# The front of a two-layer trunk kernel: a modulation unit, a mean and two head tiles in another order

## The chip, the cores and the metric

The kernel runs on one core of one Trainium2 chip. The metric is the device time of one execution in microseconds; the time before is the median of three runs. Five engines work side by side, each on its own queue of instructions in program order: PE (TensorE), ACT (ScalarE), DVE (VectorE), POOL (GpSimd) and SP (SyncE, which here only issues transfers). They meet at semaphores, and all of these waits are written out by hand.

## The reference, cut to what matters

Two layers of a diffusion trunk, each a SwiGLU feed-forward part, a token mixer and a second feed-forward part. 512 latent tokens and 256 context tokens of width 1024 go through the same weights. Ahead of each part the input is normalised and modulated, with columns that come from a vector c (or c_ctx for the context):

```
mod_x = (silu(c) @ w_mod[l] + b_mod[l]).reshape(1, 9, 1, d)
def sandwich_in(h, m, sub, p):
    return rms_norm(h, p['norm_pre'][sub]) * (1 + m[:, 3 * sub + 1]) + m[:, 3 * sub]
def swiglu(h, wg, wu, wd):
    return (silu(h @ wg) * (h @ wu)) @ wd
```

The change concerns the start of layer 0: the first two of the nine modulation vectors (shift and scale of part 0), the root mean square of the input, and the first tiles of `h @ wg` and `h @ wu`.

## The kernel before, in words

All tokens lie feature-major, 128 features to a partition tile, and are worked on in two halves of 384 tokens (n = 0 and 1; half 0 has 256 context and 128 latent tokens). A product is made of three matmuls per 128 rows of weights: every fp32 operand is split into a high and a low part, and `three` (L2326 to L2328) adds high x high, high x low and low x high. A weight tile (`raw`, 4 buffers) is split by ACT (`w_hi`, L1074, high part) and by DVE (`w_lo`, L1608) or POOL (L941, for tiles 0 and 1 only), into one of two buffers `wsp`.

The front of the program, up to the first feed-forward part, does this:

- SP issues the constants, the context, x, and then 16 tiles of w_mod of 512 KB each, four for each of four modulation units (L821 to L825), into 6 buffers. From tile 6 on each waits until PE has used the buffer: tile m waits for `mod0_used` of m - 5, so tiles 14 and 15 wait for the first two quarters of unit 2. Behind tile 15 on the same queue stand the weight tiles (`load_tile`, L675 to L679, two transfers each); the first four of them wait for nothing.
- PE turns x (L2944). Unit u of the modulation is `mod_first(u)` (L2367 to L2376): 32 small matmuls, 64 rows of the profile, a quarter for each tile. ACT evacuates it (`mod0_evac`, L1574), PE turns it (`mod0_turn`, L2385), DVE puts it in place (`mod0_place`, L2282). Units 0 and 1 are the shift, 2 and 3 the scale. When units are in place, DVE's `columns` makes the shift columns (i = 1, L1673) or the scale columns (i = 0, an addition on L1675 and a product on L1677).
- ACT squares x (`square`, L1114, 8 tiles for each half; from the fifth on, each waits for a sum that frees its buffer), and POOL adds the squares (L855). PE forms the `mean` of a half (L2346), ACT takes the `root` (L1122), DVE the reciprocal (`inv_root`, L1685), and PE spreads it over the partitions (`spread`, L2363). The first square of half 1 writes the sums of half 0, and so waits for the mean of half 0.
- PE turns the rows of the small vectors (`turn_rows`, L2930), two in flight; DVE copies them (`rows_evac`, L2277).
- Then the head: for each pair of the 8 input tiles of a half, DVE multiplies by the root and the scale (`pre`, L1707), ACT adds the shift and rounds (`high`, L1129), DVE makes the low part (L1714). PE runs the four head tiles of half 0 (`lead`, `head`, L2457 to L2482), tile 0 waiting for each input tile, then tiles 1, 2, 3. Inside tile 0 stand the mean of half 1 (ahead of k = 3) and its spread (ahead of k = 7).

The step lists FIRST (L325) fix what ACT, DVE and POOL do in the head, in that order: ACT splits weight tiles 0 and 1 ahead of everything else, POOL makes their low parts, and tile 2's split stands behind the first pair of half 1.

Of the kernel before, what the change touches and what calls it, by code (L numbers as in the profile page):

```python
# [32 lines left out]
P = 128  # L33
D = 1024
KD = D // P
# [127 lines left out]
HEAD = 4  # L163
# [118 lines left out]
def first_tile0(l, sub): return mix_tile0(l) if sub == 1 else ffn_tile0(l, sub // 2)  # L282
# [110 lines left out]
NSQ = 4  # L393
# [74 lines left out]
def hybrid_backbone_kernel(nc, x, c, ctx_in, c_ctx, w_mod, b_mod, norm_pre, norm_post, ffn_w_gate, ffn_w_up,  # L468
# [3 lines left out]
    with stack:  # L472
# [585 lines left out]
        def _(act):  # L1058
# [57 lines left out]
            def root(l, sub, post, n):  # L1116

                nt = halves_of(l, sub, post)[n][1] // P
                e = MEAN_AT[l, sub, post, n]
                act.wait_ge(stat_mm, e + 1)  # L1120
                sums = ps[:, 6 + e % 2, HW:HW + nt]
                act.activation(sums, sums, ACT.Sqrt, bias=epsc).then_inc(std_done, 1)  # L1122
# [447 lines left out]
            def mod0_evac(u):  # L1570
                act.wait_ge(mod0_used, 4 * (u + 1))
                if u >= 2:
                    act.wait_ge(mod_tr, u - 1)
                act.activation(macc[:, u % 2, 0:P], ps[:, u % 2, 0:P], ACT.Copy).then_inc(mod0_out, 1)  # L1574
# [2 lines left out]
                square(0, 0, 0, 0, k)  # L1577
            mod0_evac(0)
            mod0_evac(1)
            root(0, 0, 0, 0)  # L1580
            for k in range(KD):
                square(0, 0, 0, 1, k)
                if k == KD - 2:
                    mod0_evac(2)
                    mod0_evac(3)
            for l in range(L):
                for sub in range(3):
                    steps(lead_steps(l, sub, "ACT"), (l, sub - 1) if sub else (l - 1, 2), (l, sub))
# [7 lines left out]
        def _(dve):  # L1596
# [65 lines left out]
            def columns(l, sub, i):  # L1662

                m, b = modL[l], vecA[:, l]
                part = (1, 0, 2)[i]
                dve.wait_ge(mod_sum, l * MOD_UNITS + 6 * sub + 2 * (part + 1))
                if i < 2 and (l, sub) != (0, 0):
                    dve.wait_ge(hlo_done, KD * pre_event(l, sub, 0))
                if i == 2 and (l, sub) != (0, 0):
                    dve.wait_ge(x_done, KD * post_event(l, sub, 0))  # L1670
                r = slice((3 * sub + part) * KD, (3 * sub + part + 1) * KD)
                if part == 0:
                    link(dve.tensor_tensor(gcol[:, 1], m[:, r], b[:, r].unsqueeze(2).broadcast_to([P, KD, 2]), ALU.add))  # L1673
                    return
                link(dve.tensor_tensor(colt[:], m[:, r], b[:, r].unsqueeze(2).broadcast_to([P, KD, 2]), ALU.add))  # L1675
                gain = b[:, (VA_PRE if part == 1 else VA_POST) + sub * KD:][:, 0:KD].unsqueeze(2).broadcast_to([P, KD, 2])
                link(dve.scalar_tensor_tensor(out=gcol[:, i], in0=colt[:],  # L1677
                                              scalar=1.0 if part == 1 else 1.0 if sub == 1 else 0.5, in1=gain,
                                              op0=ALU.add if part == 1 else ALU.mult, op1=ALU.mult))

            def inv_root(l, sub, post, n):
                nt = halves_of(l, sub, post)[n][1] // P
                e = MEAN_AT[l, sub, post, n]
                dve.wait_ge(std_done, e + 1)
                dve.reciprocal(inv[:, e % 2, 0:nt], ps[:, 6 + e % 2, HW:HW + nt]).then_inc(inv_done, 1)  # L1685
# [594 lines left out]
            def mod0_place(u):  # L2280
                dve.wait_ge(mod_tr, u + 1)
                dve.tensor_copy(modT[:, 4 * u:4 * u + 4],  # L2282
                                ps[:, 2 + u % 2, 0:P].rearrange("p (a b) -> p a b", b=32)[:, :, 0:2]
                                ).then_inc(mod_sum, 1)

            rows_evac(0)
            for i in range(2 * KD):
                dve.wait_ge(xtr, i + 1)
                n, k = i // KD, i % KD
                dve.tensor_copy(xT[:, k, n * HW:(n + 1) * HW], ps[:, 2 + i % 4, 0:HW]).then_inc(xev, 1)  # L2290
            inv_root(0, 0, 0, 0)
            mod0_place(0)
            for i in range(1, 2 * L):
                rows_evac(i)
            for u in range(1, MOD0):
                mod0_place(u)
            columns(0, 0, 0)
            columns(0, 0, 1)
            for l in range(L):
                for sub in range(3):  # L2300
                    steps(lead_steps(l, sub, "DVE"), (l, sub - 1) if sub else (l - 1, 2), (l, sub))
# [21 lines left out]
        def _(pe):  # L2323
# [9 lines left out]
            def mean(l, sub, post, n):  # L2333

                nt = halves_of(l, sub, post)[n][1] // P
                e = MEAN_AT[l, sub, post, n]
                if e >= 2:
                    rstd_used(*MEANS[e - 2])
                pe.wait_ge(acc_done, last_add(l, sub, post, n) + 1)
                sums = [acc[post]]  # L2340
                if paired(l, sub, post, n, KD - 1):
                    pe.wait_ge(pair_done, pairs_at(l, sub))
                    sums.append(pair2[0])
                for t in range(nt):
                    for m, s in enumerate(sums):
                        ins = pe.matmul(ps[:, 6 + e % 2, HW + t:HW + t + 1], s[:, t * P:(t + 1) * P], ones[:, 0:1],  # L2346
                                        start=m == 0, stop=m == len(sums) - 1)
                ins.then_inc(stat_mm, 1)
# [32 lines left out]
            def mod0_turn(u):  # L2381
                pe.wait_ge(mod0_out, u + 1)
                if u >= 2:
                    pe.wait_ge(mod_sum, u - 1)
                pe.transpose(ps[:, 2 + u % 2, 0:P], macc[:, u % 2, 0:P], ident).then_inc(mod_tr, 1)  # L2385
# [71 lines left out]
            def head(l, sub, n, k, ready):  # L2457
# [3 lines left out]
                pe.wait_ge(wlo_done, splits_before(t) + 1 + RAW)  # L2461
                output(HEAD_BANKS[n][k], t % 2, KD, a, w, normal, ready)

            def input_ready(l, sub, n):
                return lambda k: k < KD and pe.wait_ge(hlo_done, KD * pre_event(l, sub, n) + k + 1)

# [9 lines left out]

            def lead(hooks, prev, cur):

                for k in range(HEAD):
                    if k == 2 and cur != (0, 0):  # L2480
                        pe.wait_ge(yadd_done, last_down0(*prev) + DOWN_OUT + 2)
                    head(*cur, 0, k, small_steps(hooks, k, prev, cur, None if k else input_ready(*cur, 0)))  # L2482
# [469 lines left out]
            mod_first(1)  # L2952
            pe.wait_ge(xev, 2 * KD)
            mod0_turn(0)
            mean(0, 0, 0, 0)
            pe.wait_ge(vec_in, 16 * (11 * L - 8))
            for i in range(1, 2 * L):
                turn_rows(i)
            mod_first(2)
            mod0_turn(1)  # L2960
            spread(0, 0, 0, 0)
            mod_first(3)
            mod0_turn(2)
            mod0_turn(3)
            for l in range(L):
                for sub in range(3):
                    lead(lead_steps(l, sub, "PE"), (l, sub - 1) if sub else (l - 1, 2), (l, sub))
                    late = mixer(l) if sub == 1 else ffn(l, sub // 2)
                    last_pass(l, sub, late)
                    tail(tail_steps(l, sub, "PE"), (l, sub), after(l, sub))  # L2970
# [25 lines left out]
```

## Time and profile before

| what | value |
| --- | --- |
| median of 3 runs | 2900.89 us (2899.87 to 2901.56) |
| the profiled execution's own time | 2905.59 us |
| its span | 2903.7 us, 44761 instructions |
| busy share of the span | PE 95%, weight loads 91%, DVE 70%, ACT 38%, POOL 27% |
| moved by DMA | 332.25 MB, mean 114 GB/s |

PE is the matmul engine and PEld its weight loads, which overlap the matmuls. A row of a timeline has the start in us from the start of the span, the duration, the engine, the line, the operation, the tiles (written <- read) and their shapes, and how many such instructions follow each other; in brackets stands the idle time of the engine ahead of it and what ended that. Two rows of the profile can belong to one matmul of fp32 operands. PEclk is the granted clock of TensorE: 1.00 is 2.4 GHz and 0.50 is 1.2 GHz.

### The profile page before, as it was taken

The numbers are of one execution on the slowest core, as the hardware profiler recorded it, in microseconds if no ns is written. First come the engines' busy times: TensorE is split into PE (matmuls) and PEld (weight loads), VectorE is DVE, ScalarE is ACT, GpSimd is POOL, SyncE is SP. The second block draws the span as 40 slices with busy tenths as digits, with TensorE's granted clock in tenths as the row PEclk, the third lists the DMA queues.
The fourth block names the chain that finished last, engine by engine and source line by source line (L and its number), as shares of the span: only waits on it lengthen the run. The fifth ranks groups of instructions, "written<-read, shape, count | busy, mean of one in ns | idle before, by whom it ended". The sixth has DMA issues, their size and how long they took to land.

```text
span 2903.7 us, 44761 instructions
## 1 busy us (share of the span) xinstructions
PE 2766.2 (95%) x17136; PEld 2643.6 (91%) x17136; DVE 2025.4 (70%) x3474; ACT 1098.8 (38%) x1896; POOL 792.8 (27%) x609
## 2 busy tenths in 40 slices
PE   6999999999999899999999999999999998899998
PEld 5999999988878889999999999999988877899997
DVE  5876889667345778989886888889656447664334
ACT  3312324453353452324245333324444534522234
POOL 3700313240042275312225821313230023400002
PEclk8999999999999999999999999999999999999999
DMA  7454443451311352443434443443542412453333
GB/s 238 131 149 130 139 131 95 139 153 53 94 55 34 103 159 77 131 133 91 136 98 141 142 120 103 127 127 87 153 134 59 126 33 81 138 146 88 92 95 112
DMA packets 468351, 332.25 MB, mean 114 GB/s; under 512 B 36150, under 2 KB 419484, under 8 KB 467628
## 3 DMA queue, kind: packets, MB, share of 16 engines
q1 hardware_dynamic: 459568, 304.65, 36.7%
q10 hardware_dynamic: 8572, 24.74, 2.4%
q8 instruction: 137, 2.24, 0.3%
q14 instruction: 74, 0.61, 0.1%
HBM read 312.11 MB, written 17.22 MB: 113 GB/s over the span
## 4 chain that ended last, share of the span: by engine, by line
PE 73%; DVE 13%; issue 5%; ACT 5%; POOL 3%; DMA 2%; SPq 0%; ACTq 0%; DVEq 0%; POOLq 0%
PE ps L2326 22%; PE ps L2328 21%; PE ps L2327 21%; ACT wsp L1074 2%; DVE macc L1651 2%; DVE wsp L1608 2%; POOL scr L855 2%; PE ps L2794 2%; PE ps L2769 1%; PE ps L2770 1%; DVE hn L1714 1%; PE ps L2781 1%; ACT hn L1129 1%; PE ps L2393 1%; DMA raw<-in_ffn_w_gate 1%
## 5 line engine op out<-in xcount | busy, mean ns | idle before, releaser
L2326 PE MATMUL ps<-hn,wsp 128*128 128x384 f32 (+1 forms) x2400 | 781.3, 326 | 40.6 <-DVE hn L1714 23.0
L2327 PE MATMUL ps<-hn,wsp 128*128 128x384 f32 (+1 forms) x2400 | 772.5, 322 | 0.0
L2328 PE MATMUL ps<-hn,wsp 128*128 128x384 f32 (+1 forms) x2400 | 771.8, 322 | 0.0
L1608 DVE TENSOR_TENSOR wsp<-raw,wsp 128x1024 fp32r<-128x1024 f32 (+2 forms) x304 | 347.1, 1142 | 323.2 <-ACT wsp L1074 321.8
L2326 PEld LDWEIGHTS ps<-hn,wsp 128*128 128x128 f32 x2400 | 457.0, 190 | 58.7 <-issue 18.7
L1074 ACT ACTIVATE wsp<-raw 128x1024 fp32r<-128x1024 f32 (+2 forms) x344 | 325.0, 945 | 475.7 <-PE ps L2328 249.4
L2327 PEld LDWEIGHTS ps<-hn,wsp 128*128 128x128 f32 x2400 | 457.6, 191 | 0.0
L2328 PEld LDWEIGHTS ps<-hn,wsp 128*128 128x128 f32 x2400 | 457.2, 191 | 0.0
L2326 PE MATMUL ps<-aT,wsp 128*128 128x384 f32 (+1 forms) x1344 | 441.0, 328 | 15.4 <-DVE wsp L1608 5.6
L2328 PE MATMUL ps<-aT,wsp 128*128 128x384 f32 (+1 forms) x1344 | 435.4, 324 | 0.0
L2327 PE MATMUL ps<-aT,wsp 128*128 128x384 f32 (+1 forms) x1344 | 435.4, 324 | 0.0
L1651 DVE SCALAR_TENSOR_TENSOR macc<-modw,silc,macc 128x512 f32<-128x512 f32 x448 | 347.2, 834 | 0.0
L855 POOL TENSOR_TENSOR scr<-scr 128x384 f32<-128x384 f32 (+1 forms) x158 | 161.1, 1023 | 585.7 <-ACT scr L1114 576.7
L2326 PEld LDWEIGHTS ps<-aT,wsp 128*128 128x128 f32 x1344 | 254.4, 189 | 22.5 <-DVE wsp L1608 7.4
L2327 PEld LDWEIGHTS ps<-aT,wsp 128*128 128x128 f32 x1344 | 254.7, 190 | 0.0
L2328 PEld LDWEIGHTS ps<-aT,wsp 128*128 128x128 f32 x1344 | 254.7, 189 | 0.0
L923 POOL TENSOR_TENSOR wsum<-raw 128x512 f32<-128x512 f32 x46 | 62.7, 1362 | 608.6 <-DMA raw<-in_ffn_w_up 527.6
L1088 ACT ACTIVATE wsp<-raw 128x512 fp32r<-128x512 f32 x184 | 115.8, 630 | 212.9 <-PE ps L2328 185.3
L1619 DVE TENSOR_TENSOR wsp<-raw,wsp 128x512 fp32r<-128x512 f32 x184 | 157.8, 858 | 44.2 <-ACT wsp L1088 43.8
L1088 ACT ACTIVATE wsp<-wsum 128x512 fp32r<-128x512 f32 x138 | 86.9, 629 | 118.5 <-PE ps L2328 96.6
L2326 PE MATMUL ps<-tD,wsp 128*128 128x384 f32 x368 | 124.2, 338 | 0.5 <-DVE wsp L1619 0.5
L963 POOL TENSOR_TENSOR decay<-decay,cst 128x1536 f32<-128x1536 f32 (+1 forms) x8 | 25.9, 3232 | 361.0 <-DVE qrT L2083 361.0
(296 smaller groups left out, 4853.2 us busy)
## 6 DMA issues: line engine op xcount, KB each, us to landing
modw<-in_w_mod SPq DMA_DIRECT2D x144, 512.0 KB, 3.9
raw<-in_ffn_w_gate SPq DMA_DIRECT2D x188, 256.0 KB, 3.4
raw<-in_ffn_w_up SPq DMA_DIRECT2D x188, 256.0 KB, 4.1
raw<-in_ffn_w_down SPq DMA_DIRECT2D x96, 256.0 KB, 3.1
raw<-in_ffn_w_down SPq DMA_DIRECT2D x128, 192.0 KB, 2.7
raw<-in_w_in SPq DMA_DIRECT2D x96, 256.0 KB, 3.1
raw<-in_w_out SPq DMA_DIRECT2D x64, 256.0 KB, 3.2
spill<-xT ACTq DMA_DIRECT2D x4, 3072.0 KB, 10.1
```

The lines of the kernel that those rows point to most:

```text
L855: pool.tensor_tensor(acc[post][:, 0:w], acc[post][:, 0:w], sq2[i % NSQ][:, 0:w], ALU.add).then_inc(acc_done, 1)
L923: pool.tensor_tensor(wsum[:, 0], up[:, 0:W], up[:, W:2 * W], ALU.add).then_inc(wsum_done, 1)
L1074: act.activation(wsp[:, t % 2, 0, 0:width], raw[:, t % RAW, 0:width], ACT.Copy).then_inc(whi_done, 1)
L1088: act.activation(wsp[:, (t0 + z // 2) % 2, 0, z % 2 * W:(z % 2 + 1) * W], src, ACT.Copy).then_inc(whi_done, 1)
L1129: ins = act.activation(hn[:, 0, k, s:s + sw], tmp2[k % 2][:, s - a:s - a + sw], ACT.Identity, bias=gcol[:, 1, k, v:v + 1])
L1608: dve.tensor_tensor(wsp[:, t % 2, 1, 0:width], raw[:, t % RAW, 0:width], wsp[:, t % 2, 0, 0:width].bitcast(F32), ALU.subtract).then_inc(wl ...
L1619: dve.tensor_tensor(wsp[:, (t0 + z // 2) % 2, 1, at], src, wsp[:, (t0 + z // 2) % 2, 0, at].bitcast(F32), ALU.subtract).then_inc(wlo_done, 1)
L1651: ins = dve.scalar_tensor_tensor(out=macc[:, v], in0=w, scalar=silc[:, v, k:k + 1], in1=macc[:, v], op0=ALU.mult, op1=ALU.add)
L2326: pe.matmul(dst, w(0), x(0), start=first, stop=False)
L2327: pe.matmul(dst, w(0), x(1), start=False, stop=False)
L2328: return pe.matmul(dst, w(1), x(0), start=False, stop=last)
L2794: ins = pe.matmul(ps[:, 6 + i % 2, 0:VD], ptb[:, i % 2, s], va[:, s, h * VD:(h + 1) * VD], start=s == 0, stop=s == ns - 1)
```

## The change

On PE, `mod_first(2)` moves ahead of the mean of half 0, the turns of units 1 and 2 stand together ahead of the spread, and identity matmuls whose result nobody reads are put in: 4 ahead of the turn of unit 3 and 16 behind it (bank 7), and 4 between head tiles 1 and 2 (bank 4). Head tiles 0 and 1 of half 0 run side by side, two input tiles at a time. On ACT the root of half 0 moves behind four squares of half 1 and the evacuation of unit 2, and the evacuation of unit 3 behind all the squares. On DVE unit 0 is put in place ahead of the reciprocal, and the shift columns are made as soon as unit 1 is in place. SP's and POOL's programs are as before.

```diff
             mod0_evac(1)
-            root(0, 0, 0, 0)
             for k in range(KD):
                 square(0, 0, 0, 1, k)
-                if k == KD - 2:
+                if k == NSQ - 1:
                     mod0_evac(2)
-                    mod0_evac(3)
+                    root(0, 0, 0, 0)
+            mod0_evac(3)
...
+            mod0_place(0)
             inv_root(0, 0, 0, 0)
-            mod0_place(0)
             for i in range(1, 2 * L):
                 rows_evac(i)
-            for u in range(1, MOD0):
+            mod0_place(1)
+            columns(0, 0, 1)
+            for u in range(2, MOD0):
                 mod0_place(u)
             columns(0, 0, 0)
-            columns(0, 0, 1)
...
+            def warm(bank, count):
+                for _ in range(count):
+                    pe.matmul(ps[:, bank, 0:P], ident, ident, start=True, stop=True)
+            def head_pair(l, sub, n, ready, free):
+                t = first_tile0(l, sub) + HEAD * n
+                a, w = halves_of(l, sub, 0)[n]
+                for k in range(0, KD, 2):
+                    for i in range(2):
+                        if k == 0:
+                            pe.wait_ge(wlo_done, splits_before(t + i) + 1 + RAW)
...
+                        for kk in (k, k + 1):
+                            if i == 0:
+                                ready(kk)
+                            ins = three(ps[:, HEAD_BANKS[n][i], 0:w], weight((t + i) % 2, kk * P),
+                                        lambda p: normal(p, kk, a, w), kk == 0, kk == KD - 1)
+                        if k == KD - 2:
+                            ins.then_inc(unit_done, 1)
...
-                for k in range(HEAD):
+                if cur == (0, 0):
+                    head_pair(*cur, 0, small_steps(hooks, 0, prev, cur, input_ready(*cur, 0)), None)
+                    warm(HEAD_BANKS[0][2], 4)
+                for k in range(2 if cur == (0, 0) else 0, HEAD):
...
             mod0_turn(0)
+            mod_first(2)
             mean(0, 0, 0, 0)
             pe.wait_ge(vec_in, 16 * (11 * L - 8))
             for i in range(1, 2 * L):
                 turn_rows(i)
-            mod_first(2)
             mod0_turn(1)
+            mod0_turn(2)
             spread(0, 0, 0, 0)
             mod_first(3)
-            mod0_turn(2)
+            warm(7, 4)
             mod0_turn(3)
+            warm(7, 16)
```

## Rows read from the trace of the kernel before

**Rows 1.** The page's busy times: engine, busy us, share of the span, instructions.

```profile
PE 2766.2 (95%) x17136; PEld 2643.6 (91%) x17136; DVE 2025.4 (70%) x3474; ACT 1098.8 (38%) x1896; POOL 792.8 (27%) x609
```

**Rows 2.** The chain that ended last, from 0 to 130 us: start, us, what.

```profile
59.67 1.23 DVE wsp L1608
...
71.66 0.45 PE ps L2326
```

**Rows 3.** Busy time of each engine by stretch, with the clock, DMA share and GB/s.

```profile
core 0: us, PE busy (x) PEld busy (x) DVE busy (x) ACT busy (x) POOL busy (x), PEclk, DMA share, GB/s
26.00:28.00 2.00, 0.62 (x3) 0.62 (x4) 0.00 (x0) 1.15 (x1) 1.18 (x2) 0.67 1.03 385
...
33.40:33.60 0.20, 0.20 (x9) 0.04 (x2) 0.00 (x0) 0.00 (x0) 0.15 (x1) 0.76 1.05 410
...
42.00:44.00 2.00, 0.00 (x0) 0.00 (x0) 1.11 (x4) 2.00 (x5) 2.00 (x2) 0.50 0.88 229
...
56.00:58.00 2.00, 2.00 (x10) 2.00 (x10) 1.14 (x2) 0.48 (x1) 0.00 (x0) 0.65 0.00 0
```

**Rows 4.** SP's issue of w_mod tile 11, and that transfer's time from issue to landing.

```profile
23.49 0.45 SPq L825 DMA_DIRECT2D modw<-in_w_mod  x1
...
modw<-in_w_mod SPq DMA_DIRECT2D x1, 512.0 KB, 6.8
```

**Rows 5.** Timeline of PE, from 27 to 57 us.

```profile
27.38 1.44 PE L2346 MATMUL ps<-cst,scr 128*128 128x1 f32 x6 [1.61 <-POOL scr L855]
...
29.60 0.46 PE L2930 MATMUL ps<-cst,vstage 120*128 120x120 f32 x1 [0.19 <-DVE vecA L2277]
...
29.99 3.64 PE L2376 MATMUL ps<-modw,silz 128*32 128x128 f32 x64
...
33.73 0.83 PE L2363 MATMUL ps<-cst,inv 128*128 128x128 f32 x6
...
54.21 0.69 PE L2326 MATMUL ps<-hn,wsp 128*128 128x384 f32 x1 [0.63 <-DVE hn L1714]
...
55.34 1.48 PE L2363 MATMUL ps<-cst,inv 128*128 128x128 f32 x6
```

**Rows 6.** Timeline of ACT, from 25 to 43 us.

```profile
25.57 0.28 ACT L1574 ACTIVATE macc<-ps 128x128 f32<-128x128 f32 x1 [2.02 <-PE ps L2376]
25.87 1.28 ACT L1122 ACT_TABLE_LOAD   x1
...
28.86 0.24 ACT L1122 ACTIVATE ps<-ps,kc 128x3 f32<-128x3 f32 x1 [1.71 <-PE ps L2346]
29.02 2.62 ACT L1114 ACTIVATE scr<-xT 128x384 f32<-128x384 f32 x6
...
38.92 0.28 ACT L1574 ACTIVATE macc<-ps 128x128 f32<-128x128 f32 x1 [4.95 <-PE ps L2376]
...
41.78 1.06 ACT L1074 ACTIVATE wsp<-raw 128x1024 fp32r<-128x1024 f32 x1 [0.73 <-DMA raw<-in_ffn_w_up]
```

**Rows 7.** Timeline of DVE, from 29 to 45 us.

```profile
29.12 0.18 DVE L1685 RECIPROCAL inv<-ps 128x3 f32<-128x3 f32 x1 [5.45 <-ACT ps L1122]
...
29.27 0.27 DVE L2277 COPY vecA<-ps 128x120 f32<-128x120 f32 x1
...
40.03 0.93 DVE L1677 SCALAR_TENSOR_TENSOR gcol<-colt,vecA 128x16 f32<-128x16 f32 x1
...
41.21 1.40 DVE L1707 SCALAR_TENSOR_TENSOR ps<-xT,gcol,ps 128x256 f32<-128x256 f32 x4
...
43.50 1.39 DVE L1714 SCALAR_TENSOR_TENSOR hn<-ps,gcol,hn 128x256 fp32r<-128x256 f32 x4 [0.89 <-ACT hn L1129]
```

**Rows 8.** Timeline of POOL, from 39 to 46 us.

```profile
39.93 1.00 POOL L855 TENSOR_TENSOR scr<-scr 128x384 f32<-128x384 f32 x1 [3.20 <-ACT scr L1114]
...
41.13 4.67 POOL L941 TENSOR_TENSOR wsp<-raw,wsp 128x1024 fp32r<-128x1024 f32 x2 [0.20 <-ACT wsp L1074]
```

**Rows 9.** The product of L1677 over the whole span: ns min/median/max, first and last start.

```profile
L1677 DVE SCALAR_TENSOR_TENSOR gcol<-colt,vecA x12: 174/174/931, 40.0 to 2844.0; 128x16 f32<-128x16 f32 x12
```

More of the change, by code:

```diff
@@ L2462, in head @@
                 output(HEAD_BANKS[n][k], t % 2, KD, a, w, normal, ready)
+            def warm(bank, count):
[8 more added lines that the diff above has]
+                            pe.wait_ge(wlo_done, splits_before(t + i) + 1 + RAW)
+                            if i == 1 and free is not None:
+                                pe.wait_ge(*free)
+                        for kk in (k, k + 1):
[5 more added lines that the diff above has]
+                            ins.then_inc(unit_done, 1)
             def input_ready(l, sub, n):
```

## The prediction, made before the changed kernel had run

> **What bounds the kernel now.** I read the page first [rows 1]: TensorE is busy for 95% of the span, so nearly all of the 2903.7 us is matmul time that this change leaves alone. It touches only the front; what can move is the moment at which the head tiles get going, and all that follows is the same work, moved as a block.
>
> The chain of waits over the first 130 us comes next. The reader is to see that it changes hands often there: squares and their sums, the mean, unit 2, the landing of the second weight tile, its split on ACT, then in turn DVE and ACT for the normalised input, up to the spread of half 1's root, whose end I call S. From S it runs over ACT and DVE (one link is the low part of tile 2 at 59.67) until PE takes a tile at 71.66 [rows 2]. So S is the number to predict, and what PE does between S and 71.66 has slack.
>
> The stage table gives the clock [rows 3]: 0.67 of full in 26 to 28, after a stretch with 0.62 us of PE work, a rise at 33.5, 0.50 in 42 to 44, and full only from about 57.4 on. The first head tile runs at 1.2 GHz.
>
> **Part 1: unit 2 ahead of the mean.** `mod_first(2)` needs tile 11 of w_mod, issued at 23.49 and landed 6.8 later, at 30.29 [rows 4]; nothing in the change moves that issue. The last quarter of the unit's matmuls costs 3.64 / 4 = 0.91 at 1.2 GHz, to 31.20. The mean (1.44) now stands behind it and ends at 32.64; before, it ended at 27.38 + 1.44 = 28.82 [rows 5]. Its sums were there at 27.4, so this wait for a transfer is new: +3.8.
>
> In exchange tiles 14 and 15 of w_mod, whose issue waits for the first two quarters of unit 2, go out some 4 us earlier, and with them the eight weight transfers behind them on SP's queue. The 0.73 that ACT waited for the second weight tile [rows 6] is gone. Landing earlier still gives nothing, because of what follows.
>
> **Part 2: the root behind four squares.** The first square of half 1 overwrites the sums that the mean reads, so ACT is idle until 32.64. Then come four squares (2.62 / 6 = 0.44 each, 1.75), the evacuation of unit 2 (0.28), the table load (1.28) and the root (0.24) [rows 6], and the reciprocal (0.18) [rows 7]: 32.64 + 3.73 is 36.4, before 29.30. The load is the point: before, it ran at 25.87, inside the wait for the mean. It stood right ahead of the instruction that needs it, so it now comes after the evacuation with nothing to hide it. Bounds: 0, if it is put ahead of the squares, and 1.28; I take 1.28, since in before it directly followed the last step ahead of the root.
>
> The Trainium skill (ScalarE: Activation LUTs, What ACT_TABLE_LOAD costs) gives a switch of tables 1283 ns and a drain of about 1380 ns on top. The load's length agrees; of the drain no row shows anything, as the step before ended at 25.85 [rows 6]. By the page's figure the sum would be 1.4 more.
>
> DVE is queued behind that root: the copies of vector rows (0.27 the first [rows 7]) come after the reciprocal, and `turn_rows(3)` needs the first of them. PE therefore stands from about 33.4 to 36.7, and the clock falls, as it did in 26 to 28.
>
> **Part 3: PE from 36.7 to the end of unit 3 (M).** turn_rows(3) 0.4 (29.60 to 29.99), two turns at the mean's 0.24 a row 0.5, the spread 1.15 (54.21 + 1.13 is its start, 1.48 less the overlap of its last row), unit 3 3.5 (3.64 less the same) [rows 5]: 42.25 at 1.2 GHz. An earlier rise of the clock halves what is left. Before, it rose 6.1 after the mean had begun, 3.5 into unit 2, and 3.2 after 54.21 [rows 3, 5]; the same here would be 42.8, 42.2 or 39.9. I take M = 42.0, ends 41.0 and 42.3. Before, unit 3 ended at 38.86, as ACT's evacuation began at 38.92 [rows 6]. So +3.1, though tile 15 is there long before.
>
> **Part 4: from M to the first input tile.** Let e = M + 0.06 be the start of unit 3's evacuation. ACT then splits both weight tiles, 1.06 each [rows 6]; POOL makes the low part of the first from e + 1.42 to e + 3.78 (4.67 / 2) [rows 8]. On PE, warm(7, 4) is 8 rows at 0.11 (the spread's 0.83 at 2.4 GHz, six rows, less latency [rows 5]), so the last turn starts at e + 0.85 instead of e + 0.33. DVE's copy and first addition follow, and the product of L1677 would start at e + 1.6: after POOL has begun. Of 12 such products 174 ns is the median and 931 the maximum [rows 9]; that one began at 40.03, while a POOL add ran from 39.93 to 40.93, and ended at 40.96 [rows 7, 8]. Here POOL's instruction lasts 2.35, so I let the product end at e + 3.8, and `pre` start at e + 3.9. Bounds: e + 1.9 (no wait; the shift columns, done earlier, save 0.2) and e + 3.9. I take the upper one, since the one row of the kind ended with POOL's instruction. Before, `pre` started at 41.21, e + 2.3.
>
> **Part 5: the head.** A pair of input tiles costs DVE 1.40 and 1.39 [rows 7], 2.7 with overlap. From `pre` to the low part of k = 6 that is 3 x 2.7 + 1.35 + 0.7 = 10.15, with 0.5 for the root and reciprocal between, 10.6. Before it took 13.0 (41.21 to 54.21, where PE starts on k = 6 [rows 5]): ACT was at the second split until 42.84, and then stood for a mean at 1.2 GHz. head_pair puts tile 1's k = 0, 1 ahead of tile 0's k = 2, and they wait for POOL's second low part at e + 6.15. Tile 0 starts at e + 5.95; six matmuls are 1.1 at 2.4 GHz (three took 1.13 at 1.2), so both parts end by e + 8.2, and k = 2 is ready at e + 8.65: the mean isn't held. warm(7, 16), 32 rows at 0.11, ends near e + 4.7 and holds nothing. After k = 6, three matmuls and the spread took 2.6 (54.21 to 56.82), at 2.4 GHz 1.3. S = e + 3.9 + 10.6 + 1.3 = e + 15.8 = 57.9; before 56.82.
>
> After S the pairing spares PE 18 of tile 1's 24 matmuls, but tile 2's low part ended at 59.67 + 1.23 = 60.90 [rows 2], S + 4.1, and comes no earlier. warm(4, 4), 0.9, lies in that gap too. For the chain this is worth nothing.
>
> **Sum**: +3.1 (M), +1.6 (e to `pre`), -2.4 and -1.3 (the head) = +1.0. The profiled execution took 2905.59 with a span of 2903.7, 4.7 above the median of 2900.89; differences go onto the median: 2901.9. A measurement of this kernel can tell some 0.2%, 5.8 us, from no change; this is within it.
>
> **Rivals.** (a) No contention, a hidden load: the product slips in ahead of POOL (-1.95), the load is put early (-1.28), or the clock rises at 40 (-1.0). For it: the race is lost by 0.2 only. Against: warm(7, 4) stands before it. All three give 2897.7, singly about 2900: also no change. Chance 0.34; the forecast itself has 0.55.
>
> (b) Faster: transfers alone bound the front. At 385 GB/s [rows 3] a w_mod tile of 0.52 MB takes 1.36, tile 15 lands at 30.29 + 4 x 1.36 = 35.7, M = 36.4 and, without contention, S = 36.46 + 1.9 + 11.9 = 50.3: -6.5, 2894.4. For it: SP's issues do move up. Against: the spread stands ahead of unit 3 in PE's order and needs a root that can't be there before 35. It decides only if unit 3 starts by 34.5. Chance 0.06.
>
> (c) Slower: the clock is still at 1.2 GHz after M. Then the identity matmuls' 40 rows cost 0.21 each: warm(7, 16) ends at e + 8.8, 2.85 after the head could start, and at that clock the paired tiles' first halves, the mean, k = 6 and the spread put S at e + 22, +6.2 more: 2908.1. It decides from the point where warm(7, 16) ends after e + 6. For it: in before the clock stayed low from 42 to 57 in the head, with gaps. Against: it rose within unit 2, and here PE has no gap from 36.7 on. Chance 0.05. Should the clock only fall again within the paired tiles, the mean, k = 6 and the spread cost 1.9 more: 2903.8.
>
> **Numbers.** Forecast 2901.9. No change 0.55 + 0.34 = 0.89, faster 0.06, slower 0.05. The range takes in all of (a) and the fallen clock, with up to 1.2 for the scatter of the runs (2899.87 to 2901.56): 2897.5 to 2905.0.
>
> **What would show it.** In the profile after: the mean starting at about 31.2; a table load behind four squares and the root at about 36.1; PE idle from 33.4 to 36.7; unit 3 ending near 42; the product of L1677 some 2 us long; the clock full from about 42 through the head; the spread of half 1 ending near 57.9, or 56 without contention. I am wrong if the mean starts before 30, if unit 3 starts as its tiles land, or if the identity matmuls run at 1.2 GHz up to the first head tile.

## The result, and the profile of the changed kernel

The changed kernel takes 2905.3 us (median of 20 runs, 2900.56 to 2908.35); the kernel before took 2901.21 us in runs beside it (20 runs, 2897.48 to 2904.1). The ratio is 1.0016, interval 1.0011 to 1.0022: slower by 4.1 us. That is less than 0.2%, but clear of no change; the sum had given +1.0 us, and the time lies 0.3 us above the range. That margin is no more than the kernel before itself moved between its first three runs and these twenty (2900.89 and 2901.21); the larger miss is S, below.

TensorE's work is as before but for the 24 identity matmuls, two rows each (48 rows and 2.3 us more than in [rows 1]):

```profile
PE 2768.5 (95%) x17184; PEld 2646.7 (91%) x17184; DVE 2024.2 (70%) x3474; ACT 1098.3 (38%) x1896; POOL 792.6 (27%) x609
```

So what has to be explained is when that work starts. PE's timeline, 31 to 67 us (lines from L2327 on stand one further down than before, the turn of the rows at L2957; L2468 is the identity matmuls):

```profile
32.50 0.83 PE L2347 MATMUL ps<-cst,scr 128*128 128x1 f32 x6
...
37.34 0.46 PE L2957 MATMUL ps<-cst,vstage 120*128 120x120 f32 x1 [3.65 <-DVE vecA L2277]
...
39.44 3.05 PE L2377 MATMUL ps<-modw,silz 128*32 128x128 f32 x64
42.42 1.16 PE L2468 MATMUL ps<-cst 128*128 128x128 f32 x8
43.41 0.27 PE L2386 MATMUL ps<-cst,macc 128*128 128x128 f32 x1
43.52 3.74 PE L2468 MATMUL ps<-cst 128*128 128x128 f32 x32
51.02 0.41 PE L2327 MATMUL ps<-hn,wsp 128*128 128x384 f32 x1 [3.77 <-DVE hn L1714]
...
55.28 0.78 PE L2347 MATMUL ps<-cst,scr 128*128 128x1 f32 x6
...
60.73 0.45 PE L2327 MATMUL ps<-hn,wsp 128*128 128x384 f32 x1 [0.44 <-DVE hn L1714]
...
61.38 0.93 PE L2364 MATMUL ps<-cst,inv 128*128 128x128 f32 x6
```

Against [rows 5]: the mean stands at 32.50 instead of 27.38, behind unit 2's last tile. PE then has nothing to do for 3.65 us until the vector rows are copied (37.34). Unit 3 ends at 42.5. The first head tile starts at 51.02 after 3.77 us without work. The spread of half 1 (L2364) ends at 61.38 + 0.93 = 62.31, against 55.34 + 1.48 = 56.82 before: S is 5.5 us later.

ACT's timeline answers to [rows 6]:

```profile
33.43 1.76 ACT L1114 ACTIVATE scr<-xT 128x384 f32<-128x384 f32 x4 [5.95 <-PE ps L2347]
35.10 0.26 ACT L1574 ACTIVATE macc<-ps 128x128 f32<-128x128 f32 x1
35.37 1.28 ACT L1122 ACT_TABLE_LOAD   x1
36.66 0.24 ACT L1122 ACTIVATE ps<-ps,kc 128x3 f32<-128x3 f32 x1
...
42.56 0.28 ACT L1574 ACTIVATE macc<-ps 128x128 f32<-128x128 f32 x1 [3.99 <-PE ps L2377]
42.74 1.99 ACT L1074 ACTIVATE wsp<-raw 128x1024 fp32r<-128x1024 f32 x2
```

The table load, which before ran inside a wait at 25.87, now stands on the path between unit 2's evacuation and the root. Neither split waits for a transfer: the 0.73 of the second one in [rows 6] is gone.

DVE's timeline and POOL's, the places to look at:

```profile
36.93 0.18 DVE L1685 RECIPROCAL inv<-ps 128x3 f32<-128x3 f32 x1 [9.33 <-ACT ps L1122]
...
43.72 0.17 DVE L2282 COPY modT<-ps 128x8 f32<-128x8 f32 x1 [4.63 <-PE ps L2386]
43.92 2.33 DVE L1675 TENSOR_TENSOR colt<-modT,vecA 128x16 f32<-128x16 f32 x1
46.28 2.27 DVE L1677 SCALAR_TENSOR_TENSOR gcol<-colt,vecA 128x16 f32<-128x16 f32 x1
48.59 1.40 DVE L1707 SCALAR_TENSOR_TENSOR ps<-xT,gcol,ps 128x256 f32<-128x256 f32 x4
...
57.02 1.40 DVE L1714 SCALAR_TENSOR_TENSOR hn<-ps,gcol,hn 128x256 fp32r<-128x256 f32 x4 [1.33 <-ACT hn L1129]
```

```profile
43.86 4.66 POOL L941 TENSOR_TENSOR wsp<-raw,wsp 128x1024 fp32r<-128x1024 f32 x2 [1.58 <-ACT wsp L1074]
```

POOL starts on the two low parts at 43.86. The addition of the scale columns, 16 elements wide, starts on DVE 0.06 us later and lasts 2.33 us, to about the end of POOL's first instruction. The product, started at 46.28 with POOL in its second one, lasts 2.27 us, to the end of that: POOL is done at 43.86 + 4.66 = 48.52, the product at 48.55. Before, the product took 0.93 [rows 7] and the addition ahead of it 0.18:

```profile
39.82 0.18 DVE L1675 TENSOR_TENSOR colt<-modT,vecA 128x16 f32<-128x16 f32 x1
```

`pre` starts at 48.59, 6.0 after the evacuation of unit 3 (42.56).

The clock by stretch shows what came of that in the head:

```profile
50.00:52.00 2.00, 0.98 (x5) 0.89 (x6) 1.86 (x6) 0.75 (x3) 0.00 (x0) 0.99 0.83 241
52.00:54.00 2.00, 2.00 (x9) 2.00 (x8) 1.85 (x6) 1.38 (x4) 0.00 (x0) 0.50 0.02 5
54.00:56.00 2.00, 2.00 (x12) 2.00 (x11) 1.68 (x6) 0.00 (x0) 0.00 (x0) 0.65 0.00 0
56.00:58.00 2.00, 1.92 (x11) 1.60 (x11) 0.98 (x3) 1.51 (x5) 0.00 (x0) 1.00 0.00 0
```

The granted clock (third figure from the end) was full before the head; it fell to 0.50 just as the head's first tiles ran, after PE's 3.77 us without work, and came back at about 55.4. The mean of half 1 ran behind these matmuls, and DVE stood 1.33 for its root (the 57.02 row above); in root_back, with the clock full there, it stood 0.54.

Behind S the shift stays whole for a while: PE takes at 77.13 the tile that it took at 71.66 before [rows 2], 5.5 later. Then a transfer that both chains wait for lands sooner after its issue (changed kernel first, before second):

```profile
172.52 4.74 DMA raw<-in_ffn_w_gate
```

```profile
166.85 6.31 DMA raw<-in_ffn_w_gate
```

The two landings are 177.26 and 173.16, so 4.1 of the shift is left there in these two executions. The medians differ by as much, but that this is the reason isn't shown: the spans of the two executions, 2905.2 and 2903.7, are only 1.5 apart.

### The profile page after: what moved, and what is told of

Same layout as the page of the kernel before. It is cut to its first block, busy times and chain, and to the rows that moved or that the text cites. A ratio compares the mean times of both kernels' runs of the same rounds, so it can differ in the third digit from the quotient of the medians.

```text
span 2905.2 us, 44857 instructions
## 1 busy us (share of the span) xinstructions
PE 2768.5 (95%) x17184; PEld 2646.7 (91%) x17184; DVE 2024.2 (70%) x3474; ACT 1098.3 (38%) x1896; POOL 792.6 (27%) x609
## 4 chain that ended last, share of the span: by engine, by line
PE 74%; DVE 12%; issue 4%; ACT 4%; POOL 2%; DMA 2%; SPq 0%; ACTq 0%; DVEq 0%; POOLq 0%
PE ps L2327 22%; PE ps L2329 21%; PE ps L2328 21%; ACT wsp L1074 2%; DVE macc L1651 2%; DVE wsp L1608 2%; POOL scr L855 2%; PE ps L2821 2%; PE ps L2796 1%; PE ps L2797 1%; DVE hn L1714 1%; PE ps L2808 1%; ACT hn L1129 1%; PE ps L2394 1%; POOL wsp L864 1%
## 5 line engine op out<-in xcount | busy, mean ns | idle before, releaser
L2327 PE MATMUL ps<-hn,wsp 128*128 128x384 f32 (+1 forms) x2400 | 780.0, 325 | 38.6 <-DVE hn L1714 22.2
L2327 PEld LDWEIGHTS ps<-hn,wsp 128*128 128x128 f32 x2400 | 456.3, 190 | 55.6 <-issue 20.6
L2327 PE MATMUL ps<-aT,wsp 128*128 128x384 f32 (+1 forms) x1344 | 440.8, 328 | 14.8 <-DVE wsp L1608 5.6
L2327 PEld LDWEIGHTS ps<-aT,wsp 128*128 128x128 f32 x1344 | 254.2, 189 | 22.5 <-DVE wsp L1608 7.4
L2327 PE MATMUL ps<-tD,wsp 128*128 128x384 f32 x368 | 124.2, 338 | 0.5 <-DVE wsp L1619 0.5
```

Of the source, the lines that this page charges most:

```text
L2327: pe.matmul(dst, w(0), x(0), start=first, stop=False)
```

## The experiments

The theory (1, where an expectation numbers them) is the wait just shown: DVE's two column instructions lose the race against POOL's low parts, and all of the head comes late with them. The rival (2) is that this wait is covered anyway and the head is late for another reason: the low parts themselves, the identity matmuls ahead of the turn, or the clock. The late root is a third candidate, for what is lost ahead of that. S' is the start of half 1's first product on DVE (L1707), S + 0.05: 56.86 before, 62.35 in the changed kernel. Every kernel was timed in five rounds beside the kernel before, on the same chip. Four kernels each, then two, shared a chip; the kernel before took 2898.54, 2897.68 and 2897.66 there.

| run | differs from | `pre` starts | S' | S' to before | us | to before | ratio |
| --- | --- | --- | --- | --- | --- | --- | --- |
| the change | | 48.59 | 62.35 | +5.5 | 2905.3 | +4.1 | 1.0016 [1.0011, 1.0022] |
| turn_first | the change | 44.25 | 57.68 | +0.8 | 2899.75 | +1.2 | 1.0005 [0.9996, 1.0014] |
| pool_waits | the change | 44.48 | 57.97 | +1.1 | 2898.43 | -0.1 | 1.0 [0.9991, 1.0009] |
| root_back | the change | 44.22 | 57.18 | +0.3 | 2899.87 | +1.3 | 1.0004 [0.9995, 1.0012] |
| order_only | the change | 44.45 | 59.36 | +2.5 | 2901.7 | +3.2 | 1.001 [1.0001, 1.0019] |
| head_only | before | 40.52 | 54.83 | -2.0 | 2896.39 | -1.3 | 0.9992 [0.9983, 1.0001] |
| unit2_split | head_only | 38.98 | 53.29 | -3.6 | 2895.87 | -1.8 | 0.9993 [0.9985, 1.0002] |
| no_pair | the change | 48.77 | 63.68 | +6.8 | 2905.1 | +7.4 | 1.0024 [1.0015, 1.0033] |
| no_warm | the change | 44.35 | 59.99 | +3.1 | 2900.85 | +3.2 | 1.0011 [1.0002, 1.002] |
| root_back_waits | root_back | 42.77 | 56.26 | -0.6 | 2895.96 | -1.7 | 0.9995 [0.9986, 1.0004] |
| mean_early | unit2_split | 40.06 | 51.87 | -5.0 | 2893.36 | -4.3 | 0.9981 [0.9972, 0.999] |

In every run the time follows S' to within 1.8 us, and the intervals are some 2.6 us to either side, so the times tell only the larger differences apart. The verdicts below rest on S' and on rows, that is on one profiled execution of each kernel. The transfers scatter between these: where all of unit 2 stands ahead of the mean, its last quarter starts at 30.8 to 31.9. Differences in S' of under 1 us are therefore not read by themselves.

**turn_first: the last turn ahead of all identity matmuls**

```diff
-            warm(7, 4)
             mod0_turn(3)
-            warm(7, 16)
+            warm(7, 20)
```

> The changed kernel with the four identity matmuls ahead of unit 3's turn moved behind it (20 behind, none ahead). Theory 1 (contention: both instructions of the scale columns wait for POOL's two low parts, because the turn comes some 0.8 us late): the turn starts at e + 0.33 (e: start of unit 3's evacuation on ACT), addition and product take about 0.2 us each and end before POOL's first low part begins at e + 1.3; the pre step starts near e + 1.7 instead of e + 6.0, the spread of half 1 (S) ends near 57.9 instead of 62.3, and the time falls by some 4 us against the changed kernel, to about that of the kernel before (within 1.5 us). Theory 2 (late root: the mean behind a transfer and the bare table load set the loss; the columns' wait only lies over time that the weights' low parts on POOL need anyway): the head tiles still wait for POOL, S stays above 60.5 and the time stays over 2 us above the kernel before.

DVE's timeline, then POOL's:

```profile
43.83 0.18 DVE L1675 TENSOR_TENSOR colt<-modT,vecA 128x16 f32<-128x16 f32 x1
44.04 0.17 DVE L1677 SCALAR_TENSOR_TENSOR gcol<-colt,vecA 128x16 f32<-128x16 f32 x1
44.25 1.40 DVE L1707 SCALAR_TENSOR_TENSOR ps<-xT,gcol,ps 128x256 f32<-128x256 f32 x4
```

```profile
44.23 4.70 POOL L941 TENSOR_TENSOR wsp<-raw,wsp 128x1024 fp32r<-128x1024 f32 x2 [1.62 <-ACT wsp L1074]
```

The same 40 rows of identity matmuls, four instructions in another place: the columns are done 0.02 before POOL starts, both take 0.17 to 0.18, and S' falls by 4.7 (4.3 of it are there at `pre`). The `pre` that runs beside POOL's low parts takes 1.40 as ever. Unit 3 even ends 0.4 later here (its evacuation starts at 42.93). The race is won by 0.02 in this execution, and by 0.02 and 0.03 in no_warm and order_only; how it came out in the others that were timed isn't shown. The next run takes that chance away.

**pool_waits: POOL waits for the scale columns**

```diff
                     if kind == "split":
+                        pool.wait_ge(dchain, 5)
                         for t in range(CONV):
```

> The changed kernel with one wait added: POOL begins the low parts of weight tiles 0 and 1 only when the scale columns are done; the turn stays behind the four identity matmuls. Theory 1: addition and product take about 0.2 us each and end near 44.3, POOL starts there instead of 43.86, so the pre step starts near 44.4 instead of 48.59, S is near 58.3, the time falls by 3.5 to 4 us against the changed kernel. If it is the identity matmuls ahead of the turn as such that cost (and not POOL), nothing changes: pre step after 48. Theory 2: S above 60.5, as the low parts of POOL end even later.

Here the turn still stands behind the four identity matmuls (43.55), so the race is decided by a wait alone. DVE, then POOL (lines one further down):

```profile
44.06 0.17 DVE L1676 TENSOR_TENSOR colt<-modT,vecA 128x16 f32<-128x16 f32 x1
44.27 0.17 DVE L1678 SCALAR_TENSOR_TENSOR gcol<-colt,vecA 128x16 f32<-128x16 f32 x1
```

```profile
44.53 4.70 POOL L942 TENSOR_TENSOR wsp<-raw,wsp 128x1024 fp32r<-128x1024 f32 x2 [2.09 <-DVE gcol L1678]
```

The low parts end at 49.23, 0.7 later than in the changed kernel, and S' is 4.4 earlier. So it is the wait, neither the low parts nor the place of the matmuls; theory 2 falls, and with the wait gone the time can't be told from before.

**root_back: the root of half 0 ahead of the squares again**

```diff
             mod0_evac(1)
+            root(0, 0, 0, 0)
             for k in range(KD):
                 square(0, 0, 0, 1, k)
                 if k == NSQ - 1:
                     mod0_evac(2)
-                    root(0, 0, 0, 0)
```

> The changed kernel with the root of half 0 back at its old place on ACT, ahead of the squares of half 1, so that the table load runs in the wait for the mean. Theory 1: the reciprocal comes at about 33.8 instead of 36.93, PE's turn of the last vector rows moves from 37.3 to 34.1, but the turns of units 1 and 2 then wait for unit 2's evacuation behind four squares (about 35.6), so unit 3 ends near 40 instead of 42.5; POOL's sums of squares run until about 42.4, so its low parts start behind the scale columns, whose two instructions wait at most 1 us each for a sum; the pre step starts near 43, S near 57, the time is about that of the kernel before. Theory 2: the same gain of 2.5 at unit 3's end, and S 2.5 earlier (59.8), as only the root's lateness is taken away.

The reciprocal comes at 33.10 instead of 36.93 and the turn of unit 3 at 40.78 instead of 43.41, so the late root is worth 2.6 of the way to the scale columns. `pre` starts only at 44.22: POOL's sums end sooner too, and its low parts start at 41.80, 0.11 ahead of the product.

```profile
41.29 0.58 DVE L1675 TENSOR_TENSOR colt<-modT,vecA 128x16 f32<-128x16 f32 x1
41.91 2.27 DVE L1677 SCALAR_TENSOR_TENSOR gcol<-colt,vecA 128x16 f32<-128x16 f32 x1
...
51.85 1.39 DVE L1714 SCALAR_TENSOR_TENSOR hn<-ps,gcol,hn 128x256 fp32r<-128x256 f32 x4 [0.54 <-ACT hn L1129]
```

```profile
41.80 4.65 POOL L941 TENSOR_TENSOR wsp<-raw,wsp 128x1024 fp32r<-128x1024 f32 x2
```

The expectation had the race won here, and it was lost for the product: that part was a miss. S came near the 57 expected (57.14) by luck, with `pre` 1.2 later than the 43 expected and the way from there to S shorter by as much.

**root_back_waits: the same, with POOL waiting as in pool_waits**

```diff
+                        pool.wait_ge(dchain, 5)
```

> The changed kernel with the root back at its old place and POOL's low parts behind the scale columns: both suspected costs taken away. Theory 1: in root_back the product still waited 2.27 for POOL's first low part; with the wait it takes 0.2, the pre step starts near 42.1 instead of 44.2, S near 55.0 to 55.3 (57.14 there), the time 1 to 3 us below the kernel before. If the low parts on POOL bound the head (theory 2), they now start later, and S stays at 57 or above.

The product takes 0.17 and `pre` starts at 42.77, 1.45 earlier, but S' gains 0.9 only (55.0 to 55.3 was expected). 0.7 of the shortfall comes from unit 3, whose evacuation starts at 40.66 here and at 39.93 in root_back. For the rest, POOL's second low part now lands late for the paired tile 1, for which PE stands 1.00, and the mean (49.24) and the root (50.00) come late with it: the delay of POOL is then the next wait.

**order_only: neither identity matmuls nor pairing**

```diff
-            warm(7, 4)
             mod0_turn(3)
-            warm(7, 16)
...
-                if cur == (0, 0):
-                    head_pair(*cur, 0, small_steps(hooks, 0, prev, cur, input_ready(*cur, 0)), None)
-                    warm(HEAD_BANKS[0][2], 4)
-                for k in range(2 if cur == (0, 0) else 0, HEAD):
+                for k in range(HEAD):
```

> The changed order of unit 2, mean, root, evacuations and shift columns alone: no identity matmuls, head tiles one after the other as in the kernel before. Theory 1: unit 3 ends at 42.5 as in the changed kernel, the turn starts at e + 0.33 and the columns win against POOL; the pre step starts near 44.2, 3 us later than in the kernel before; the clock falls in the gap ahead of the head, as it did before, and S ends 2 us later than before (58.8), the time is 1 to 2.5 us above the kernel before. Theory 2: the same or worse, as the late root alone makes the whole loss: S near 62, 4 us above the kernel before.

The columns take 0.17 each, `pre` starts at 44.45, and the clock is low through the head. S' is +2.5 (+2.0 was expected): the price of the new order by itself, with no column waiting behind POOL.

**no_warm: pairing kept, no identity matmuls**

```diff
-            warm(7, 4)
             mod0_turn(3)
-            warm(7, 16)
...
-                    warm(HEAD_BANKS[0][2], 4)
```

> The changed kernel without any identity matmuls, head tiles paired. Theory 1: the turn follows unit 3's evacuation at once, the columns end before POOL starts, pre step at 44.4; the clock falls in the gap ahead of the head, and with paired tiles at 1.2 GHz the mean comes later: S between 59 and 61, time 1.5 to 4 us above the kernel before. If the clock does not matter to the head (DVE and ACT bound), S is 57.7 as with the turn first.

`pre` starts at 44.35 as in turn_first (44.25); the two differ in the identity matmuls and so in the clock. The stretch 52 to 54, here and then in turn_first:

```profile
52.00:54.00 2.00, 2.00 (x10) 2.00 (x9) 0.00 (x0) 0.57 (x3) 0.00 (x0) 0.50 0.09 23
```

```profile
52.00:54.00 2.00, 1.93 (x11) 1.43 (x10) 1.66 (x6) 0.93 (x4) 0.00 (x0) 1.00 0.01 2
```

At 0.50 the fifteen matmuls ahead of it hold the mean until 52.12 (50.66 in turn_first) and DVE stands 2.90 for its root. S' is 59.99 against 57.68: the identity matmuls are worth 2.3 where they don't cost the race.

**no_pair: the head tiles one after another, identity matmuls kept**

```diff
-                if cur == (0, 0):
-                    head_pair(*cur, 0, small_steps(hooks, 0, prev, cur, input_ready(*cur, 0)), None)
-                    warm(HEAD_BANKS[0][2], 4)
-                for k in range(2 if cur == (0, 0) else 0, HEAD):
+                for k in range(HEAD):
```

> The changed kernel with the four head tiles one after the other as before (identity matmuls of the front kept, those between tiles 1 and 2 gone). Theory 1: the columns still wait for POOL (pre step at 48.6), the pairing saves nothing on the chain: S 61.5 to 62.5 and the time within 1.2 us of the changed kernel, some 4 us above the kernel before. If pairing holds the mean (theory 3), S is over 1 us earlier than in the changed kernel and the time lower by that.

The race is lost as in the change (2.26 and 2.27, `pre` at 48.77). The clock falls at 49.6, ahead of the head, and is at 0.50 until past 66 instead of 55.4, the spread takes 1.48, and S' is 63.68, 1.3 later than with the pairing. That was not expected, nor was the time (+7.4 to before, where some +4 was). The earlier return of the clock went with the denser, paired head; that it comes from it isn't shown, since the clock also fell at another moment here.

**head_only: the order of before, with the pairing, 16 identity matmuls behind the last turn, 4 behind the pair of tiles, and the shift columns early**

```diff
-            for u in range(1, MOD0):
+            mod0_place(1)
+            columns(0, 0, 1)
+            for u in range(2, MOD0):
                 mod0_place(u)
             columns(0, 0, 0)
-            columns(0, 0, 1)
...
+                if cur == (0, 0):
+                    head_pair(*cur, 0, small_steps(hooks, 0, prev, cur, input_ready(*cur, 0)), None)
+                    warm(HEAD_BANKS[0][2], 4)
+                for k in range(2 if cur == (0, 0) else 0, HEAD):
...
             mod0_turn(3)
+            warm(7, 16)
```

> The kernel before (its order of unit 2, mean, root and evacuations) with the paired head tiles, 4 identity matmuls between head tiles 1 and 2, 16 behind unit 3's turn, none ahead of it, and the shift columns ahead of the scale's. Theory 1 (the late root and the columns' wait for POOL are the whole loss; clock and pairing gain some us of the head): unit 3 ends at 38.9 as before, the pre step starts at 41.0, the clock stays full from 39 through the head, S comes near 54 instead of 56.8, time 2 to 3 us below the kernel before. Theory 3 (the pairing or the identity matmuls hold the mean and cost by themselves): S at 56 or later, time not below the kernel before.

(`warm` and `head_pair` are those of the change.) S' falls by 2.0 (2.8 was expected), and 0.5 of that is unit 3's last tile, whose matmuls start at 37.73 here and at 38.21 before. The product still lasts 0.94, behind the last addition of squares on POOL (39.45 to 40.46), as before the change [rows 7, 8].

**unit2_split: head_only, with the first quarter of unit 2 ahead of the mean and the second behind it**

```diff
             mod0_turn(0)
+            mod_first(2, (0,))
             mean(0, 0, 0, 0)
+            mod_first(2, (1,))
...
-            mod_first(2)
+            mod_first(2, (2, 3))
```

(`mod_first` takes its quarters as an argument; ACT evacuates unit 2 after six squares and unit 3 after the last.)

> As head_only, but only the first quarter of unit 2 goes ahead of the mean, the second right behind it, the other two stay behind the turned rows; unit 3's evacuation goes behind all the squares. Nothing waits for the transfer of tile 11, and tiles 14 and 15 are still issued some 2 to 4 us earlier than in the kernel before. Theory 1: mean ends at 28.8 to 29, reciprocal at 29.5, unit 3 ends near 36.5, the second weight tile is split by 40, S near 51.5 to 53, time 3 to 5 us below the kernel before. If the transfers are no faster when issued earlier, S is as in head_only.

PE's timeline:

```profile
27.22 0.64 PE L2377 MATMUL ps<-modw,silz 128*32 128x128 f32 x16 [0.54 <-DMA modw<-in_w_mod]
27.79 1.14 PE L2347 MATMUL ps<-cst,scr 128*128 128x1 f32 x6
28.86 1.08 PE L2377 MATMUL ps<-modw,silz 128*32 128x128 f32 x16
```

Only the tile that has landed goes ahead of the mean, which nearly keeps its place (27.79; 27.38 before), and the issue of the weights still moves up (30.41 against 33.09 before). The product takes 0.18 and S' is 53.29. ACT's first `high` (41.13) now stands behind the second weight split, which waited for its transfer.

**mean_early: unit2_split, with the mean of half 1 ahead of the head**

```diff
             mod0_turn(3)
-            warm(7, 16)
+            mean(0, 0, 0, 1)
+            warm(5, 12)
...
-    "ACT": [("split",), ("pre", 0, 0), ("pre", 0, 2), ("root", 1), ("pre", 0, 4), ...
+    "ACT": [("split", 0), ("pre", 0, 0), ("split", 1), ("root", 1), ("pre", 0, 2), ("pre", 0, 4), ...
-    "DVE": [("pre", 0, 0), ("pre", 0, 2), ("pre", 0, 4), ("root", 1), ...
+    "DVE": [("pre", 0, 0), ("pre", 0, 2), ("root", 1), ("pre", 0, 4), ...
-    "PE": {(0, 3): ("mean", 0, 1), (0, 7): ("spread", 0, 1)},
+    "PE": {(0, 5): ("spread", 0, 1)},
```

> A version meant to be faster than both: unit2_split with the mean of half 1 on PE right behind unit 3's turn (12 identity matmuls behind it), its spread ahead of k = 5 of tile 0, and ACT making the first pair's high parts ahead of the second weight split. Theory 1 (what is left of the head is DVE and ACT in turn, 2.85 per pair): the first high part comes at 39.7 instead of 41.1, no step waits for the mean or the root, and half 1's first product starts at 50 to 51 (53.29 in unit2_split, 56.86 in the kernel before); time 4 to 6 us below the kernel before. If the weights' low parts on POOL bound tile 0 and 1, it starts at 52 or later and gains under 1.5 us over unit2_split.

DVE's timeline, from the scale columns to the root of half 1:

```profile
39.85 0.18 DVE L1676 SCALAR_TENSOR_TENSOR gcol<-colt,vecA 128x16 f32<-128x16 f32 x1
40.06 1.40 DVE L1706 SCALAR_TENSOR_TENSOR ps<-xT,gcol,ps 128x256 f32<-128x256 f32 x4
...
45.77 0.17 DVE L1684 RECIPROCAL inv<-ps 128x3 f32<-128x3 f32 x1
```

The reciprocal of half 1 comes 5.7 after `pre` instead of 9.7 (58.33 after 48.59 in the change), and DVE waits for no root in the head. S' is 51.87, a little over the 50 to 51 expected, because unit 3's last tile landed at 38.0 instead of 36.95. At 2893.36 us against 2897.66 it is the one version that is clearly faster than the kernel before, by 4.3 us, and so than the change. Its head isn't free of waits either: on PE the paired tile 1 waits 1.34 for POOL's second low part, and the clock is at 0.50 from 45.8 to 49.2.

```profile
45.68 0.61 PE L2326 MATMUL ps<-hn,wsp 128*128 128x384 f32 x1 [1.34 <-POOL wsp L941]
```

## Why the prediction was wrong

**Up to the end of unit 3 it was right.** Part 1: the mean behind the transfer, 32.50 for the 31.2 predicted (the tile was issued at 24.23 and landed at 31.9, not 23.49 and 30.3). Half of these 1.3 came back by luck: the mean ran at full clock, 0.83 for the 1.44 taken. Part 2: the root at 36.66 for 36.1, the table load unhidden on the way, no further stall beside it; PE without work for 3.65 from 33.7 on. Part 3: M is 42.5 for 42.0, the clock back at 41.7. root_back confirms the cause: with the root back in its place the turn is 2.6 earlier, of the 3.6 by which M is later than before.

**The failed step is Part 4's term from unit 3's evacuation to `pre`: the wait behind POOL was mis-sized.** The prediction let only the product lose the race, "so I let the product end at e + 3.8, and `pre` start at e + 3.9", and took that as the upper bound. It started at e + 6.0: against e + 2.3 before, the sum's +1.6 was +3.7. The mechanism was the one named, in the place named, but the addition ahead of the product lost too: POOL began 0.06 us before it, each of the two then waited for a POOL instruction of its own, and 4.6 us went instead of some 2. The prediction gives the addition no time of its own; 0.2 ahead of its product at e + 1.6 it stands at e + 1.4, level with POOL's e + 1.42. The turn came at e + 0.85 as predicted, but POOL began at e + 1.30, since ACT's split started 0.18 after e and not after the whole 0.28 of the evacuation. The upper bound had to hold two instructions of DVE against two of POOL; it held one against one. turn_first and pool_waits show the size: without the wait S' is 4.7 and 4.4 earlier.

The Trainium skill (SBUF — State Buffer, SBUF: two separate sides) calls the pair of ports that VectorE and GpSimd share an exclusive lock: of an instruction of VectorE with two SBUF inputs and one of GpSimd that reads SBUF, the one that starts first keeps it for its whole length, and the other waits. The runs agree: an addition and a product of 16 elements a row took 2.33 and 2.27 behind low parts of 2.35. L1707 and L1714, one input of which lies in PSUM, took 1.39 to 1.40 beside low parts (turn_first, pool_waits) and behind them (the change).

**Part 5 came out 1.8 too low** (10.6 + 1.3 predicted, 12.14 + 1.58 measured). Three things: the pairs take 2.85 each, not 2.7, since ACT's `high` holds DVE 0.15 in each; the third low part waited 1.33 for the root of half 1; and k = 6 to S took 1.6. The prediction had priced the clock's fall within the paired tiles at +1.9 and kept it out of the sum. It did fall, and the size of that can be read from root_back: there too POOL is done (46.45) before the head starts (46.65), the head starts 2.43 after `pre` as in the change, and the clock stays full. The wait for the root is 0.54 instead of 1.33, and `pre` to S takes 12.92 instead of 13.72. So 0.8 of the 1.8 hang on the clock, less than the 1.9 priced, as it was back at 55.4, ahead of k = 6 and the spread; 1.0 is missing at full clock too. The 0.15 for ACT could have been read before:

```profile
46.35 1.39 DVE L1714 SCALAR_TENSOR_TENSOR hn<-ps,gcol,hn 128x256 fp32r<-128x256 f32 x4 [0.15 <-ACT hn L1129]
```

In turn_first, also at full clock, `pre` to S takes 13.4, as the root is late for another reason: with `pre` early, the identity matmuls keep PE from the head until 47.81, though its input was made from 45.80 on, and POOL's second low part, done at 48.93, is awaited by the paired tile 1 (in pool_waits PE stands 0.82 for it, up to 49.27); the mean stands behind both. So the two gains that the sum took as independent, an early `pre` and a short head, were not.

The terms close: predicted S 57.9, then +0.5 (M), +2.1 (e to `pre`), +1.8 (the head) is 62.3, measured 62.31. Of that +5.5 against before the time kept 4.1, which nothing in the prediction foresaw: the time is off by 3.4, the moment S by 4.4.

**The rivals.** (a) didn't come true: the race, taken as lost by 0.2 at the product, was lost twice, by 0.06 at the addition and then again at the product. With it won (turn_first, pool_waits) the time is that of before, as that rival said, though S' is then 57.7 to 58, not 56. (b) fell: unit 3 started at 39.44, five us after the 34.5 from which it would have decided. (c) fell as it was put: the clock was back before M, and the identity matmuls took 3.74 / 32 = 0.12 a row.

**What each part is worth**, by S': the order alone +2.5 (order_only); with the pairing +3.1 (no_warm); with all identity matmuls behind the turn too +0.8 (turn_first); with four of them ahead of the turn +5.5 (the change). Four matmuls that put the last turn 0.5 us later behind the evacuation (0.85 instead of 0.33) cost 4.7, with the clock that fell in the gap behind it. On the order of before the pairing, the identity matmuls and the early shift columns gain 2.0, 0.5 of which is an earlier transfer (head_only).

What stays open: why the shift of 5.5 us at S ends as 4.1 in the medians. The chain shows one transfer that takes up 1.6 of it near 175 us, and further on the two traces drift apart and together by more than that. Whether the race was lost in all of the twenty timed executions isn't shown either.

## What to carry to other kernels

When a small step on the path of VectorE reads two operands from SBUF, look up what GpSimd will be doing at that moment, and price every such instruction, not just one, at the whole length of a GpSimd instruction: here two of 0.17 became 4.6 us. Order such a race with a wait, as in pool_waits; by place alone it was won by 0.02 to 0.03 us here. Work that is moved ahead of a step must already have its data: a quarter of the unit ahead of the mean brought S' 1.5 forward (the times can't tell the two apart), the whole of it made the mean wait for a transfer.

## What the runs showed of the hardware

- Two short DVE instructions one after the other, 0.03 us apart, each waited for a POOL instruction of its own (2.33, 2.27): POOL's second one started at 46.17, 0.11 ahead of the second of them. In root_back the addition waited out a sum on POOL (0.58, to 41.87; POOL's sums ended at 41.84), and the product the first low part.
- The granted clock fell at 51.97 in the head of the change, 1 us after a gap of 3.77 us in PE's work, in order_only at 46.9, at the end of one of 3.09, and in mean_early at 45.8, after one of 1.34. It stayed full in root_back after 2.03, in head_only after 1.64 and in pool_waits after 0.82. So the length of the last gap alone doesn't decide; what does isn't shown here. It came back at 55.4 in the change and only past 66 without the pairing (no_pair).
- The table load, 1.28, began 0.01 after the evacuation and the root 0.01 after the load: nothing was lost around it.
